# Gate and up products of a feed-forward layer by one level of Strassen's scheme, float32, one core

### What is the reference?

```python
D_MODEL, SEQ, DEPTH, D_FF = 1024, 256, 2, 2816

def second_block(x, ...):
    for layer in range(DEPTH):
        h = rms_norm(x, norm1_g[layer])
        ...                                  # four mixers, gated and merged
        x = x + merged @ w_out[layer]
        h2 = rms_norm(x, norm2_g[layer])     # 256 x 1024
        x = x + (jax.nn.silu(h2 @ w_ffn_gate[layer]) * (h2 @ w_ffn_up[layer])) @ w_ffn_down[layer]
    return rms_norm(x, final_g)
```

### Which lines change?

The chunks i = 1 to 5 of gate and up, in both layers, are made by one level of Strassen's scheme (in Winograd's form). A chunk's weights are cut in halves of the inner dimension (features) and of the columns, the activations in halves of the features and of the tokens. Seven products of quarters take the place of eight; each has 128 tokens, half of the inner dimension and half of the chunk's columns. VectorE makes four sums of weight quarters for each chunk (one in place, over `b12`), and four sums of activation quarters once for each layer. The products go to seven banks. ScalarE copies the first to SBUF, VectorE adds the seven up to the four quarters of the result, ScalarE takes Silu of a gate chunk in SBUF, VectorE multiplies. The first chunk of gate and of up, and the down product, stay as they were. The loads stay as they were.

```diff
@@ -2347,10 +2348,142 @@
         def after_ffn(l):
             return ("m1", l + 1) if l < L - 1 else "final2"
 
+        FAST = [(i, which) for i in range(1, 6) for which in range(2)]
+        MOVED = P // 2 * KD
+        token_sums = [arena[:, pool0 + 6144 + n * MOVED:pool0 + 6144 + (n + 1) * MOVED].rearrange("p (k t) -> p k t", k=KD // 2) for n in range(4)]
+
+        def quarters(i):
+
+            return min(4, NF - 4 * i) // 2
+
+        def weight_quarters(w, i):
+
+            c = quarters(i) * P
+            return [[w[:, 4 * a:4 * a + 4, b * c:(b + 1) * c] for b in range(2)] for a in range(2)]
+
+        def weight_sums(n, i):
+
+            c = quarters(i) * P
+            o = pool0 + n % 2 * 3072
+            return [arena[:, o + m * 1024:o + m * 1024 + 4 * c].rearrange("p (k n) -> p k n", k=4) for m in range(3)]
+
+        def kept(n, i):
+
+            o, c = pool0 + 8192 + n % 2 * 1024, quarters(i) * P
+            return [arena[:, o + m * 256:o + m * 256 + c].rearrange("p (m t) -> p m t", t=P) for m in range(4)]
+
+        def part_of(b, i):
+
+            return b[:, 0:quarters(i) * P].rearrange("p (m t) -> p m t", t=P)
+
+        up_sums = arena[:, pool0 + 10240:pool0 + 11264].rearrange("p (f t) -> p f t", t=S)
+
+        def weight_sums_vector(dve, l, n):
+
+            i, which = FAST[n]
+            m = ffn_at[l] + 2 * i + which
+            (b11, b12), (b21, b22) = weight_quarters(slot(m), i)
+            t1, t2, t4 = weight_sums(n, i)
+            dve.wait_ge(loaded[home[m]], 16 * fills[m])
+            if n >= 2:
+                dve.wait_ge(*tensor.at("product", l, n - 2, 4))
+            V.tensor_tensor(t1, b12, b11, ALU.subtract).then_inc(*vector.mark("weights", l, n, 1))
+            V.tensor_tensor(b12, b22, b12, ALU.subtract).then_inc(*vector.mark("weights", l, n, 3))
+            dve.wait_ge(*vector.now("weights"))
+            V.tensor_tensor(t2, b22, t1, ALU.subtract).then_inc(*vector.mark("weights", l, n, 2))
+            dve.wait_ge(*vector.now("weights"))
+            V.tensor_tensor(t4, b21, t2, ALU.subtract).then_inc(*vector.mark("weights", l, n, 4))
+
+        def token_sums_vector(dve, l):
+
+            s1, s2, s3, s4 = token_sums
+            (a11, a12), (a21, a22) = [[h[:, 4 * b:4 * b + 4, a * P:(a + 1) * P] for b in range(2)] for a in range(2)]
+            dve.wait_ge(*vector.now("normed"))
+            V.tensor_tensor(s1, a21, a22, ALU.add).then_inc(*vector.mark("token_sums", l, 1))
+            V.tensor_tensor(s3, a11, a21, ALU.subtract).then_inc(*vector.mark("token_sums", l, 3))
+            dve.wait_ge(*vector.now("token_sums"))
+            V.tensor_tensor(s2, s1, a11, ALU.subtract).then_inc(*vector.mark("token_sums", l, 2))
+            dve.wait_ge(*vector.now("token_sums"))
+            V.tensor_tensor(s4, a12, s2, ALU.subtract).then_inc(*vector.mark("token_sums", l, 4))
+
+        def products_tensor(pe, l, n):
+
+            i, which = FAST[n]
+            (b11, b12), (b21, b22) = weight_quarters(next_weights(pe), i)
+            t1, t2, t4 = weight_sums(n, i)
+            t3 = b12
+            s1, s2, s3, s4 = token_sums
+
+            def product(p, w, tokens):
+                b = take(pe, "product", l, n, p)
+                for m in range(quarters(i)):
+                    for k in range(4):
+                        last = mm(b[:, m * P:(m + 1) * P], w[:, k, m * P:(m + 1) * P], tokens[:, k, :], k, 4)
+                last.then_inc(*tensor.mark("product", l, n, p))
+
+            first, second = h[:, :, 0:P], h[:, :, P:S]
+            product(1, b11, first[:, 0:4])
+            product(2, b21, first[:, 4:8])
+            pe.wait_ge(*vector.at("token_sums", l, 4))
+            pe.wait_ge(*vector.at("weights", l, n, 2))
+            product(6, t2, s2)
+            product(5, t1, s1)
+            product(3, b22, s4)
+            product(7, t3, s3)
+            pe.wait_ge(*vector.at("weights", l, n, 4))
+            product(4, t4, second[:, 4:8])
+            chunk_read()
+
+        def products_scalar(act, l, n):
+
+            i, which = FAST[n]
+            f, nf = 4 * i, 2 * quarters(i)
+            act.wait_ge(*tensor.at("product", l, n, 1))
+            if n >= 2:
+                act.wait_ge(*vector.at("product", l, n - 2, 2))
+            SC.activation(kept(n, i)[0], part_of(bank("product", l, n, 1), i), ACT.Copy).then_inc(*scalar.mark("product", l, n, 1))
+            if which == 0:
+                act.wait_ge(*vector.at("product", l, n, 4))
+                SC.activation(hid[:, f:f + nf, :], hid[:, f:f + nf, :], ACT.Silu).then_inc(*scalar.mark("ffn_gate", l, f))
+
+        def products_vector(dve, l, n):
+
+            i, which = FAST[n]
+            c, f = quarters(i), 4 * i
+            p1, u2, u3, u4 = kept(n, i)
+            g = hid[:, f:f + 2 * c]
+            dst = up_sums[:, 0:2 * c] if which else g
+
+            def add(o, a, p, free=True):
+                dve.wait_ge(*tensor.at("product", l, n, p))
+                V.tensor_tensor(o, a, part_of(bank("product", l, n, p), i), ALU.add).then_inc(*vector.mark("product" if free else "partial", l, n, p))
+
+            dve.wait_ge(*scalar.at("product", l, n, 1))
+            add(dst[:, 0:c, 0:P], p1, 2)
+            add(u2, p1, 6)
+            dve.wait_ge(*vector.now("product"))
+            add(u4, u2, 5, free=False)
+            dve.wait_ge(*vector.now("partial"))
+            add(dst[:, c:2 * c, 0:P], u4, 3)
+            add(u3, u2, 7)
+            dve.wait_ge(*vector.now("product"))
+            if which:
+                dve.wait_ge(*scalar.at("ffn_gate", l, f))
+                V.tensor_tensor(g[:, :, 0:P], g[:, :, 0:P], dst[:, :, 0:P], ALU.mult).then_inc(*vector.mark("ffn_up", l, f, 0))
+            add(dst[:, c:2 * c, P:S], u3, 5)
+            add(dst[:, 0:c, P:S], u3, 4)
+            if which:
+                dve.wait_ge(*vector.now("product"))
+                V.tensor_tensor(g[:, :, P:S], g[:, :, P:S], dst[:, :, P:S], ALU.mult).then_inc(*vector.mark("ffn_up", l, f))
+                book.new[("vector", "ffn_up", l, f + 2)] = vector.n["ffn"]
+
         def ffn_tensor(pe, l):
             for i in range(6):
                 nf = min(4, NF - 4 * i)
                 for which in ("ffn_gate", "ffn_up"):
+                    if i:
+                        products_tensor(pe, l, 2 * (i - 1) + (which == "ffn_up"))
+                        continue
                     w = next_weights(pe)
                     for m in range(0, nf, 2):
                         b = take(pe, which, l, 4 * i + m)
@@ -2407,11 +2540,17 @@
                 dve.wait_ge(*tensor.at("ffn_gate", l, f))
                 V.tensor_tensor(halves(bank("ffn_gate", l, f)), halves(bank("ffn_gate", l, f)),
                                 rstd[:, 0:S].unsqueeze(1).broadcast_to((P, 2, S)), ALU.mult).then_inc(*vector.mark("gate_scaled", l, f))
-            for f in range(0, NF, 2):
+            token_sums_vector(dve, l)
+            weight_sums_vector(dve, l, 0)
+            for f in (0, 2):
                 dve.wait_ge(*scalar.at("ffn_gate", l, f))
                 dve.wait_ge(*tensor.at("ffn_up", l, f))
                 a = hid[:, f:f + 2, :]
                 V.tensor_tensor(a, a, halves(bank("ffn_up", l, f)), ALU.mult).then_inc(*vector.mark("ffn_up", l, f))
+            for n in range(len(FAST)):
+                if n + 1 < len(FAST):
+                    weight_sums_vector(dve, l, n + 1)
+                products_vector(dve, l, n)
             for d in range(KD):
                 dve.wait_ge(*tensor.at("ffn_down", l, d))
                 V.tensor_tensor(x[:, d, 0:S], x[:, d, 0:S], bank("ffn_down", l, d)[:, 0:S], ALU.add).then_inc(*vector.mark("ffn_down", l, d))
@@ -2420,9 +2559,11 @@
 
         def ffn_scalar(act, l):
             root_scalar(act, S, ("m2", l))
-            for f in range(0, NF, 2):
-                act.wait_ge(*(tensor.at("ffn_gate", l, f) if f >= 4 else vector.at("gate_scaled", l, f)))
+            for f in (0, 2):
+                act.wait_ge(*vector.at("gate_scaled", l, f))
                 SC.activation(hid[:, f:f + 2, :], halves(bank("ffn_gate", l, f)), ACT.Silu).then_inc(*scalar.mark("ffn_gate", l, f))
+            for n in range(len(FAST)):
+                products_scalar(act, l, n)
             for d in range(KD):
                 if d == KD - 1:
                     SC.activation(warmed, eps, ACT.Sqrt).then_inc(*scalar.mark("warm"))
```

More of the change, by code:

```diff
@@ L366, in ada_chunk @@
             w_chunk(A["ada_w"][l, :, i * 512:(i + 1) * 512], KD, 512)
-        last_expert, first_block[0] = [], True
+        last_expert, ffn_at, first_block[0] = [], [], True
         for i in range(ADA_FIRST):
@@ L397, in program @@
                 w_chunk(A["w_out_2"][l, :, i * 512:(i + 1) * 512], KD, 512)
+            ffn_at.append(len(stream))
             for i in range(6):
```

### What does the profiler show before the change?

One profiled execution on the slowest core, in us unless ns is written; L12 is line 12 of the kernel. 1 busy time (PEld: TensorE's weight loads), 2 busy tenths in 40 slices (PEclk: granted clock), 3 DMA queues, 4 the chain that ended last, 5 costly groups with the idle time before them and its releaser, 6 DMA issues.

```text
span 2303.5 us, 26997 instructions
## 1 busy us (share of the span) xinstructions
PE 2179.5 (95%) x11559; PEld 1613.5 (70%) x11559; DVE 731.3 (32%) x1541; ACT 449.6 (20%) x974; POOL 88.6 (4%) x88
## 2 busy tenths in 40 slices
PE   6999999999899989988999999999999998999998
PEld 3444586655564566545878888888887788788887
DVE  2137723232426531112445423200015543241000
ACT  3004512111213320101233112100003411210000
POOL 1000010000000010000001100000000011000000
PEclk9999999999999999999999999999999999999999
DMA  9651505999832269998333214444544221344353
GB/s 370 223 206 47 196 1 210 425 417 426 331 110 76 108 257 409 425 426 362 128 110 110 74 65 155 147 146 123 151 149 143 95 96 66 110 146 146 128 144 94
DMA packets 172903, 435.00 MB, mean 189 GB/s; under 512 B 6218, under 2 KB 64498, under 8 KB 156146
## 3 DMA queue, kind: packets, MB, share of 16 engines
q1 hardware_dynamic: 171648, 430.90, 50.1%
q10 hardware_dynamic: 1138, 2.39, 0.3%
HBM read 432.23 MB, written 1.05 MB: 188 GB/s over the span
## 4 chain that ended last, share of the span: by engine, by line
PE 84%; DMA 8%; DVE 4%; ACT 2%; issue 1%; ACTq 0%; DVEq 0%
PE bank L274 80%; DMA ring<-in_exp_w_up 4%; PE bank L530 2%; PE bank L760 1%; DMA arena<-in_exp_w_up 1%; DMA cst<-in_exp_w_up 1%; DMA ring<-in_w_in 1%; DMA ring<-in_exp_w_gate 1%; DMA arena<-in_x 1%; ACT arena L730 0%; DVE arena L725 0%; ACT h L638 0%; ACT h L618 0%; PE bank L1256 0%; DVE x L1192 0%
## 5 line engine op out<-in xcount | busy, mean ns | idle before, releaser
L274 PE MATMUL bank<-h,ring 128*128 128x256 f32 (+2 forms) x3952 | 934.3, 396 | 13.6 <-ACT arena L584 4.9
L274 PEld LDWEIGHTS bank<-h,ring 128*128 128x128 f32 (+1 forms) x3952 | 748.6, 191 | 185.2 <-issue 78.2
L274 PE MATMUL bank<-arena 128*64 128x256 f32 (+13 forms) x1856 | 328.5, 370 | 27.7 <-issue 9.9
L274 PEld LDWEIGHTS bank<-arena 128*128 128x128 f32 (+5 forms) x1856 | 222.0, 186 | 118.6 <-issue 65.8
L274 PE MATMUL bank<-arena,ring 128*128 128x256 f32 x1216 | 264.9, 379 | 1.0 <-PE bank L274 1.0
L274 PEld LDWEIGHTS bank<-arena,ring 128*128 128x128 f32 x1216 | 230.1, 190 | 33.1 <-PE bank L274 1.8
L730 ACT ACTIVATE arena<-bank 128x256 f32<-128x256 f32 (+5 forms) x263 | 116.2, 461 | 593.5 <-PE bank L274 568.9
L274 PE MATMUL bank<-ring,arena 128*64 128x256 f32 x1376 | 155.2, 380 | 14.6 <-DMA ring<-in_exp_w_up 10.6
L274 PEld LDWEIGHTS bank<-ring,arena 128*64 128x64 f32 x1376 | 99.0, 137 | 76.8 <-DMA ring<-in_exp_w_up 14.7
L725 DVE COPY arena<-bank 128x256 f32<-128x256 f32 (+7 forms) x114 | 60.9, 535 | 265.4 <-PE bank L274 213.6
L597 POOL TENSOR_TENSOR arena<-arena 128x256 f32<-128x256 f32 (+1 forms) x51 | 42.7, 837 | 1533.4 <-ACT arena L584 1269.5
(11 more groups left out here) (306 smaller groups left out, 1568.2 us busy)
## 6 DMA issues: line engine op xcount, KB each, us to landing
ring<-in_w_in SPq DMA_DIRECT2D x31, 2048.0 KB, 7.9
ring<-in_exp_w_gate SPq DMA_DIRECT2D x22, 2048.0 KB, 13.0
ring<-in_exp_w_up SPq DMA_DIRECT2D x21, 2048.0 KB, 13.3
ring<-in_exp_w_down SPq DMA_DIRECT2D x20, 2048.0 KB, 16.0
ring<-in_ada_w SPq DMA_DIRECT2D x18, 2048.0 KB, 10.3
ring<-in_w_ffn_down SPq DMA_DIRECT2D x16, 1408.0 KB, 7.1
ring<-in_w_ffn_gate SPq DMA_DIRECT2D x10, 2048.0 KB, 7.8
ring<-in_w_ffn_up SPq DMA_DIRECT2D x10, 2048.0 KB, 7.8
```

The source lines that it names most:

```text
L274: return PE.matmul(o, lhsT, rhs, start=(k == 0), stop=(k == n - 1))
```

### What were the times without the change?

| | before |
|---|---|
| time, median of 3 | 2303.2 us (2302.42, 2303.20, 2308.89) |
| span of the profiled execution | 2303.5 us |
| TensorE matmuls busy | 2179.5 us, 95% of the span, 11,559 records |
| TensorE weight loads busy | 1613.5 us, 70% |
| VectorE, ScalarE, GpSimd busy | 731.3, 449.6, 88.6 us |
| chain of waits that ended last | PE 84%, DMA 8%, DVE 4%, ACT 2% |
| granted TensorE clock, all 40 slices | 9 tenths or more |
| a chunk of gate weights, issue to landing | 7.8 us median |

### What happened to the run time?

The edit saved 1.0% of the run time.

| | before | after |
|---|---|---|
| time, median | 2303.48 us (4 runs, 2302.42 to 2308.89) | 2282.1 us (4 runs, 2275.70 to 2284.22) |
| ratio, 95% interval | | 0.9898 [0.9883, 0.9913] |
| span of the profiled execution | 2303.5 us | 2273.6 us (timed at 2275.7, the lowest of the four) |
| TensorE matmuls busy | 2179.5 us | 2153.0 us |
| VectorE busy | 731.3 us | 874.3 us |

The kernel is 1.0% faster, some 23.5 us by the ratio (20 to 27 by its interval); the two medians lie 21.4 us apart. Executions of one kernel differ with the granted clock, taken as a mean over the execution: of the four after the change the one at 0.990 took 2275.70 us, the three at 0.987 and 0.988 took 2281.85 to 2284.22 us.

A forecast was written before the change was run, and what follows sets the result against it. TensorE alone was taken to set the time where the change acts. Eighteen full chunks, each 1.3 us shorter, gain 23 us; less 2 us for waits, this takes 2303.48 us to 2282 us, range 2274 to 2292.

The forecast's parts named there:

- the price of a narrow matmul: Changed gate and up chunks: 128-column records cost 0.112 us each, so a chunk takes 12.5 us instead of 13.8.
- VectorE's work stays hidden: Changed chunks: weight sums, additions and multiplications take some 8.5 of 12.5 us, made one chunk ahead, off the path.
- the lost part of the eighth: Changed chunks: 23 us gained of an ideal 31; the fixed part of twice as many weight loads is lost.
- the way in which it could have become slower: Changed chunks: non-overlapping 0.190 us weight loads make a chunk 21.3 us, 135 us more, 2438 us; chance of slower 0.05.
- waits at the first product and between products: Changed chunks: 2 us taken off the gain for these waits.

### Why was the prediction right, and where one of its reasons was not?

**The main cause: seven products for eight, each record at 0.1117 us.** In the changed stretches TensorE was busy without a pause before the change, and it is after, but for one wait of 0.45 us at the end of the second layer's. A pair of a gate and an up chunk went from 128 records of 256 columns (27.63 us) to 224 of 128 columns (25.01 us): 2.62 us, nine times over the two layers, 23.6 us. Measured were 2303.48 to 2282.1 us, a ratio of 0.9898 [0.9883, 0.9913], 23.5 us with an interval of 20 to 27; that the two figures agree to 0.1 us is chance. With the first product made twice in each chunk, everything else left as it is, a pair took 28.59 us and the kernel 2309.56 us, 1.0031 [1.0018, 1.0043] of the time before the change: the gain is the missing eighth product, and within these intervals nothing else shows in it.

**Right: the price of a narrow matmul, taken from the trace.** The forecast did not halve the 0.216 us of a wide record. It looked up a run of 32 narrow records (128 columns), each with a weight load of its own, elsewhere in the kernel, read 3.57 us for it, 0.112 us each, and so came to 12.5 us for a chunk and 23 us in all. The changed chunks run at 25.01/224 = 0.1117 us. The trace of the old kernel held the price of the new one because it held the same shape, one record close behind another.

**Right: VectorE's work stays hidden.** The forecast put it at 8.5 us of a chunk's 12.5. The trace has some 16.1 us for a pair, 8.1 for a chunk, and its waits ahead of the additions are for TensorE. With the weight sums left out the pair still took 25.01 us and the kernel 2281.17 us, a ratio of 0.9894 [0.9873, 0.9915]: taking away more than half of VectorE's work bought nothing. The order of the program would explain it, though no run took these two things away: sums for a chunk are made while TensorE is at the one before, and the seven products of a chunk go round exactly seven banks, so that each has a chunk's time to be drained.

**Wrong: what the lost part of the eighth is.** A full eighth of the nine pairs is 9 x 27.63/8 = 31.1 us, of which 23.6 came. The loss shows by itself when the old kernel makes two matmuls of 128 tokens for each of 256, and nothing else is changed: 2313.0 us, 9.4 more by the ratio. The forecast called the lost part a fixed part of each of twice as many weight loads, on top of the columns. It is no addition: with matmuls of 64 columns a record still cost 0.112 us, and the kernel took 2567.58 us (one run), where columns and a fixed part would have given some 2323. So a narrow record has a price that its columns do not change.

That this price is the weight load is likely, and not shown, since no run made the loads alone smaller. Each record has a load of its own, and in the changed stretch the loads are busy for 25.01 of 25.01 us, before it for 24.32 of 27.62; but loads of 0.192 us would be busy throughout at any pace below that. The time to issue a record is ruled out: the old kernel makes 16 records of 128 columns, with weights of 64 rows in place of 128, in 1.16 us, 0.073 us each. At 128 columns that price and the one by columns nearly meet (0.1117 us, and 0.108 for half a wide record). The forecast's number did not suffer from the wrong reason, because it was worked out from a measured pace.

The Trainium skill, "Perfetto Trace Analysis", section "Identifying the Most-Contended Engine", says that the busy share of matmuls is not a good measure of how close TensorE is to its roofline, and names the busy share of LDWEIGHTS, beside the FLOPs done, in its place. The trace agrees on the first: matmuls show 100% in both stretches. Weight loads show 88% before and 100% after, where time in which two overlap is counted once.

**Half right: the way in which it could have become slower.** The forecast feared that weight loads of 0.190 us would not overlap one another, 135 us in all. They do overlap: one lasts 0.192 us in the trace, and the next follows after 0.112 us. The duration of a record in the trace is not its pace; busy time by count is.

**Mis-sized: 2 us were taken off the gain for waits at the first product and between products.** The trace shows no wait of TensorE in the first layer's changed chunks and one of 0.45 us behind the second layer's, where the down product follows; without that term the sum was 2280, with it 2282. Single executions of the changed kernel went from 2275.7 to 2284.2 us, so the times alone could not have told the two apart. The profiled one was early: of its 29.9 us against the profiled execution of before, 5.98 were there before the first changed instruction ran, and 22.9 lie in the two stretches with the changed chunks.

### What carries over to other kernels?

Before cutting matmuls smaller, find a dense run of the small shape in a trace and take its pace (busy time by count, or start to start), not half of the large shape's. A scheme that saves an eighth of the multiplications, and halves the tokens of each matmul to do so, gains on TensorE only as long as a record becomes cheaper with its columns: in this kernel that ends at an estimated 132 float32 columns or so (256 x 0.1117/0.216), so that halving the tokens again would double the records at the same price each. The sums were free where VectorE had room and a chunk's lead: here it was idle for some 26 us of each pair's 27.6, and the change used 15 of them.

### What did the runs show of the hardware?

- Float32 records with a 128 x 128 weight load each: 0.216 us at 256 columns, 0.1117 at 128, 0.112 at 64. The step from 256 to 128 nearly follows the columns, that from 128 to 64 gains nothing.
- Each weight load under narrow records lasts 0.192 us in the trace, but a stream of them advances by 0.112 us. The Trainium skill, "TensorE: Matmul & The Clock Gate", section "LDWEIGHTS (loading the stationary operand)", puts the nanoseconds of a load at its columns divided by 1.2, by which 128 columns are estimated at 107 ns. The pace of 112 ns is near it; the duration of a single load in the trace, 192 ns, is not.
- TensorE's reads were not slowed by 9 us of VectorE's weight sums for each pair: 25.01 us with and without them.
